# Inverting 64x64 triangular blocks from 8x8 diagonal blocks instead of 16x16

## The chip, the cores and the metric

The kernel runs on one core of a Trainium2 chip. The metric is device time in microseconds (us), the median of the runs. Below, a profile of one execution is read beside it.

## What is computed

The reference is one inference step of a single decoder layer with two branches that read one input projection: an RWKV-7 recurrence (16 heads of 64) and a causal gated mixing over 128 positions. It takes 1024 prompt tokens and 8 sequences of 8 new tokens. All is float32. The part that matters here is the recurrence, which the reference writes token by token:

```
def step(S, inp):
    r_t, w_t, k_t, v_t, a_t, b_t = inp
    Sa = jnp.einsum('bhvk,bhk->bhv', S, a_t)
    S = S * w_t[:, :, None, :] + Sa[..., None] * b_t[:, :, None, :] + v_t[..., None] * k_t[:, :, None, :]
    y = jnp.einsum('bhvk,bhk->bhv', S, r_t)
    return S, y
```

The kernel does it in chunks of 64 tokens. Within a chunk the dependence of each token on the tokens before it is a unit triangular 64x64 matrix for every head, and this matrix has to be inverted before the chunk's output and the next state can be had.

## The kernel before, in words

Four phases follow each other: `phase_front` (the first 33 of 89 column tiles of the input projection), `phase_mix` (the recurrence, and beside it the other 56 tiles of the projection), `phase_sgu` and `phase_tail`. The change lies in `phase_mix` (L520 to L1405), which in the profile runs from about 880 to 2960 us.

`phase_mix` goes over 34 items: each is one chunk of 64 tokens for half of the heads (4 pairs of heads); items 0 to 31 are the prompt, 32 and 33 the sample sequences. The loop is a pipeline written out by hand (`all_slots`, L1339): a step has ten slots, `o` from 0 to 9, and in step i the slots do the middle part of item `c` = i, the preparation of item `e` = i+1 and the output of item `d` = i-1. Every engine has its own slot function (`tensor_slot`, `vector_slot`, `scalar_slot`, `pool_slot`, `sync_slot`) and carries out its work strictly in that order; semaphores hold it back where it needs another's result. After each slot's own work every engine does a share of the background product (`Stream`, L335): 168 units, each 16 k-steps of three matmuls of 364 columns. The 2688 k-steps are spread evenly over 360 slots, 7.47 to a slot, so that a unit ends every 2.14 slots. When one ends, VectorE evacuates it and ScalarE and VectorE split the weights of the unit after next into two parts (`high`, L436, and `low`, L467); SyncE then issues the load of 1 MB of weights for four units on (L385), which waits for `low`, and the store of the result (L396).

The pattern of unit ends repeats every three steps. Counted in slots from the start of step c, units end at 0.71, 2.86, 5.0, 7.14 and 9.29 where c is a multiple of 3 (called **phase A** here), at 1.43, 3.57, 5.71, 7.86 and 10.0 in the step after it (**phase B**), and at 2.14, 4.29, 6.43 and 8.57 in the third (**phase C**). Items 14, 15 and 16 are in phases C, A and B.

The inverse of an item goes through these stages:

- Slot 0: TensorE forms the products (`t_m`, L846), VectorE masks them and writes the triangular matrices, with ones on the diagonal, to `at` (`v_at`, L867).
- `s_blocks` (L904), in SyncE's slot 1: two stores of `at` to the scratch `inv_a` in memory (L910), a wait until they have landed, and one load of the diagonal blocks alone (L914), 32 blocks of 16x16, one to a partition, in `blocks`. A row of a block is one run of 64 bytes, 512 runs in all.
- `p_inverse` (L917), in GpSimd's slot 2: 14 elimination steps of two instructions each (L925, L928), then a transposing copy (L931).
- `s_inverse` (L933), in SyncE's slot 4: a wait for that copy, two stores of the inverted blocks and of their transposes to the scratch `inv_t` (L941), a wait until they have landed, and four loads that bring the block-diagonal 64x64 matrices back as `t` and `tt` (L949), two each.
- Two levels that join the blocks to 32x32 and to 64x64, in slots 6 to 9 (`t_level` L964 and `t_grow` L980, L986 on TensorE, `v_level` L997 and `v_grow` L1006, L1009 on VectorE). A level takes 8 matmuls in `t_level`, a mask, 8 or 16 matmuls in `t_grow` and one or two additions; all but the last level have the 16. The first matmul of the first level waits for all four loads; the second level waits for the additions of the first.

TensorE carries out `t_level` ahead of what `tensor_slot` has for item `e` and ahead of the slot's background matmuls. In slot 4 it now has `t_sumsq` (L773) and background only. SyncE's slots hold, besides those named, the loads of item e+1 (`s_load`, slot 2, L652 to L656, four loads) and the store of an earlier output (`s_store`, slot 3, L667).

```
            if o == 1 and c is not None:
                s_blocks(sp, c)
            if o == 2 and e is not None and e + 1 < NSTEP:
                s_load(sp, e + 1)
            if o == 3 and d is not None and d > 0:
                s_store(sp, d - 1)
            if o == 4 and c is not None:
                s_inverse(sp, c)
```

Of the kernel before, what the change touches and what calls it, by code (L numbers as in the profile page):

```python
# [43 lines left out]
T_R, T_K, T_V, T_LR, T_GR = 0, 8, 16, 24, 25  # L44
T_U, T_VG, T_GG, T_GA, T_GB, NTILE = 33, 41, 49, 57, 73, 89
N_SHIFT = 25
BASE = 16
LEVELS = (16, 32)
RMS_EPS, LN_EPS, GN_EPS = 1e-6, 1e-5, 64e-5
DECAY = 0.6065306597126334  # L50

# [12 lines left out]
          "of_pair": HP, "to_head": P, "reset": HP * CH, "sample_reset": HP * CH,  # L64
          "rmask": BATCH, **{f"lmask{b}": CH // 2 for b in LEVELS}}


def tables():
# [21 lines left out]
    }  # L90
    for b in LEVELS:
        blk = np.arange(CH // 2)[None, :] // b
# [11 lines left out]
def after(engine, sem, n):  # L104

    if not isinstance(n, int) or n > 0:
        engine.wait_ge(sem, n)


class Scope:  # L110
# [6 lines left out]
    def sb(self, name, shape, dt=F32):  # L117
        return self.stack.enter_context(self.nc.sbuf_tensor(name, shape, dt))
# [401 lines left out]
def phase_mix(nc, a, z, rstd_dram, inv_a, inv_t, yT):  # L520
# [11 lines left out]
    with ExitStack() as stack:  # L532
        sc = Scope(nc, stack)
        sb, sem = sc.sb, sc.sem
        K = 10
        J = CH // BASE
        LANES = 2 * HP * J
# [19 lines left out]
        at, t, tt = big("at"), big("t"), two("tt", [P, HP, CH])  # L557
        pl = [big(f"p{b}") for b in LEVELS]
        blocks = sb("blocks", [LANES, 2, BASE, BASE])
        grown, upper = blocks[:, 0, :, :], blocks[:, 1, :, :]  # L560
        outer = sb("outer", [LANES, BASE, BASE])
        bkt, zz = two("bkt", [P, HP, P]), two("zz", [P, HP, P])
# [10 lines left out]
        masks, resets = (col["mask"], col["sample_mask"]), (col["reset"], col["sample_reset"])  # L573
        lmask = [col[f"lmask{b}"] for b in LEVELS]
        eps = sb("gn_eps", [P, 1])
# [36 lines left out]

        NL = len(LEVELS)
        S0 = 2 * NCHUNK
# [289 lines left out]
        def s_blocks(sp, c):  # L904
# [4 lines left out]
            for h in range(2):  # L909
# [3 lines left out]
            after(sp, inv_stored, 32 * c)  # L913
            sp.dma_start(grown, inv_a[:, 0:BASE * CH].rearrange("x (i e) -> x i e", e=CH)[:, :, 0:BASE]  # L914
                         ).then_inc(at_taken, 16)

        def p_inverse(pool, c):  # L917

            pool.wait_ge(at_taken, 16 * (c + 1))
            N = BASE - 2  # L920
            for j in range(1, BASE - 1):
                n = c * N + j
# [30 lines left out]
        def t_level(pe, c, n):  # L953

            if n >= levels(c):
                return
            b = LEVELS[n]
            if n == 0:
# [53 lines left out]
        def t_sample(pe, d):  # L1012

            pe.wait_ge(sts_loaded, 16 * (d - S0 + 1))
            pe.wait_ge(m_ready, 2 * d + 2)
            pe.wait_ge(ar_ready, 3 * d + 3)
            pe.wait_ge(ltt_ready, level_at(d + 1))
            for u in range(HP):
                for h in range(2):
                    for b in range(BATCH):  # L1020
                        e = slice(b * STEPS, (b + 1) * STEPS)
                        out = by4(LL[h])[H2[h], u, :].rearrange("p (j c) -> p j c", j=2)[:, :, e]
                        mm = pe.matmul(out, sts[H2[h], b, u, :], pb(ar, d)[H2[h], u, h:h + 2, e], start=True, stop=True)
                    if u == HP - 1:
                        mm.then_inc(xr_done, 1)
# [8 lines left out]
        def t_rhs(pe, d):  # L1034

            pe.wait_ge(zv_ready, d + 1)
            pe.wait_ge(m_ready, 2 * d + 2)
            after(pe, yn_ready, d)
            if is_sample(d):
                pe.wait_ge(xr_ready, 4 * (d - S0 + 1))  # L1040
            else:
                after(pe, st_ready, d - 1)
            out = lambda u, h: quarter(BB[h], LO)[H2[h], u, :]
            for u in range(HP):
                for h in range(2):
                    if is_sample(d):
                        pe.matmul(out(u, h), xr[:, u, 0, :], ident[:, H2[h]], start=(u == 0), stop=False)
                    else:
                        pe.matmul(out(u, h), pb(ar, d)[H2[h], u, 1, :], pb(st, d)[H2[h], u, :], start=(u == 0), stop=False)
            for u in range(HP):  # L1050
                for h in range(2):
                    mm = pe.matmul(out(u, h), pb(m, d)[:, u, h, A_AT[h], :], pb(zz, d)[:, u, H2[h]], start=False,
                                   stop=(u == HP - 1))
                    if u == HP - 1:
                        mm.then_inc(x_done, 1)
# [139 lines left out]
        def tensor_slot(pe, o, c, e, d, od):  # L1195
            if d is not None:
                if od == -1 and is_sample(d):
                    t_sample(pe, d)
                if od == 0:
                    t_rhs(pe, d)  # L1200
                if od == 1:
                    t_u(pe, d)
                if od == 2:
                    t_y(pe, d)
                for b in states_in(d, od):
                    t_state(pe, d, b)
                if od == 3:
                    t_mean(pe, d)
                if od == 5:
                    t_var(pe, d)  # L1210
            if c is not None:
                if o == 0:
                    t_m(pe, c)
                    t_values(pe, c)
                if o == 1:
                    t_bkt(pe, c)
                if o >= 6:
                    (t_level if o % 2 == 0 else t_grow)(pe, c, o // 2 - 3)
            if e is not None:
                if o == 2:  # L1220
                    t_lowrank(pe, e)
                if o == 4:
                    t_sumsq(pe, e)
                if o == 6:
                    t_bonus(pe, e)

        def vector_slot(dve, o, c, e, d, od):
            if d is not None:
                if od == 2 and is_sample(d):
                    v_sample_y(dve, d)  # L1230
                if od == 0 and not is_sample(d):
                    v_decay(dve, d, 0)
                for b in states_in(d, od):
                    if is_sample(d):
                        v_decay(dve, d, b)
                    v_state(dve, d, b)
                if od == 3:
                    v_center(dve, d)
                if od == 6:
                    v_rs(dve, d)  # L1240
                    v_scale(dve, d)
            if c is not None:
                if o == 0:
                    v_mask(dve, c)
                    v_at(dve, c)
                    v_wc(dve, c)
                if o >= 6:
                    (v_level if o % 2 == 0 else v_grow)(dve, c, o // 2 - 3)
            if e is not None:
                if o == 2:  # L1250
                    v_bias(dve, e)
                if o == 3:
                    v_scan(dve, e)
                if o == 4:
                    v_k(dve, e)
                if o == 5:
                    v_norm(dve, e)
                if o == 6:
                    v_kk(dve, e)
                if o == 7:  # L1260
                    v_a(dve, e)
                    v_r(dve, e)
                if o == 8:
                    v_b(dve, e)
# [35 lines left out]
        def pool_slot(pool, o, c, e, d, od):  # L1300
            if e is not None and o == 0:
                p_kk(pool, e)
            if c is not None:
                if o == 0:
                    p_weigh(pool, c)
                    p_bonus(pool, c)
                if o == 2:
                    p_inverse(pool, c)
            if e is not None:
                if o == 3:  # L1310
                    p_cum1(pool, e)
                if o == 4:
                    p_clamp(pool, e)
                if o == 5:
                    p_rk(pool, e)
                if o == 6:
                    p_k(pool, e)
            if d is not None and od == 7:
                p_out(pool, d)

        def sync_slot(sp, o, c, e, d, od):
            if o == 1 and c is not None:
                s_blocks(sp, c)
            if o == 2 and e is not None and e + 1 < NSTEP:
                s_load(sp, e + 1)
            if o == 3 and d is not None and d > 0:
                s_store(sp, d - 1)
            if o == 4 and c is not None:
                s_inverse(sp, c)
            if o == 6 and c is not None:  # L1330
                s_gate(sp, c)
                if c == S0 - 1:
                    s_state(sp, S0)
            if o == 9 and d is not None and is_sample(d):
                s_states(sp, d)
                if d == S0:
                    s_state(sp, S0 + 1)
# [657 lines left out]
```

## Time and profile before

| | |
|---|---|
| median of 3 runs | 3932.84 us (3932.67 to 3936.29) |
| the profiled execution's own time | 3924.76 us |
| its span, first to last instruction | 3922.8 us |
| mean granted clock of TensorE | 0.945 of full speed |
| busy share of the span: PE, DVE, ACT, POOL | 90%, 44%, 28%, 21% |

PE is TensorE, DVE VectorE, ACT ScalarE, POOL GpSimd, SP SyncE; an engine's name with a q is its instruction queue where it issues a DMA. All DMAs that SyncE issues go into one hardware queue, which is served by 16 DMA engines. TensorE's clock is granted at one of two levels, 2.4 and 1.2 GHz: 1.00 and 0.50 in the profile's column PEclk, and between them where a stretch holds both.

### The profile page before, as it was taken

Reading aid. Unit: us, or ns where it says so; the run is one execution under the profiler, and the core shown is the slowest. Engines: PE = TensorE matmul, PEld = TensorE weight load, DVE = VectorE, ACT = ScalarE, POOL = GpSimd, SP = SyncE. Lnnn points to the kernel's source line nnn. Section 1 sums busy time; section 2 is a strip of 40 time slices with the busy share of each in tenths; the row PEclk is TensorE's granted clock in tenths of the full one; section 3 lists DMA queues with packets and bytes.
Section 4 is the critical chain, followed back from the end, with each engine's and each line's share of the span. In section 5 each row is a group of like instructions: output and inputs, shape, how many; then the busy total and the mean of one; then the engine's idle time right before and its main releaser. Section 6 shows DMA issues by size and latency. Waiting matters only on the chain. (4 is left out here: it accounts for less than half of the span.)

```text
span 3922.8 us, 60565 instructions
## 1 busy us (share of the span) xinstructions
PE 3520.7 (90%) x25742; PEld 3393.1 (86%) x25742; DVE 1733.5 (44%) x2100; ACT 1108.7 (28%) x1294; POOL 841.8 (21%) x1494
## 2 busy tenths in 40 slices
PE   8999999968999898898989888898977599999998
PEld 7999999968888787788888787788975499999998
DVE  6333332224544444444444444444422554554563
ACT  2000000013333343333333333333322443333432
POOL 0000000002332332323332323323312201202102
PEclk9999999988999998899999999999978799999999
DMA  4111111134444444434434443444434355455564
GB/s 155 69 70 74 67 66 67 63 114 120 125 121 120 124 122 136 120 114 126 132 114 128 120 134 116 126 115 126 140 97 180 122 166 178 166 195 184 177 213 140
DMA packets 338448, 494.35 MB, mean 126 GB/s; under 512 B 219762, under 2 KB 282754, under 8 KB 306308
## 3 DMA queue, kind: packets, MB, share of 16 engines
q1 hardware_dynamic: 325364, 460.64, 37.8%
q10 hardware_dynamic: 12240, 28.77, 1.9%
q8 instruction: 204, 3.34, 0.3%
q0 software_dynamic: 576, 1.08, 0.1%
q14 instruction: 64, 0.52, 0.0%
HBM read 412.49 MB, written 77.90 MB: 125 GB/s over the span
## 5 line engine op out<-in xcount | busy, mean ns | idle before, releaser
L510 PE MATMUL st_acc<-st_xh,st_wh 128*128 128x364 f32 (+1 forms) x2688 | 957.9, 356 | 23.2 <-DVE st_wl L470 23.2
L510 PE MATMUL st_acc<-st_xh,st_wl 128*128 128x364 f32 (+1 forms) x2688 | 904.5, 337 | 0.0
L510 PE MATMUL st_acc<-st_xl,st_wh 128*128 128x364 f32 (+1 forms) x2688 | 901.6, 335 | 0.0
L440 ACT ACTIVATE st_wh<-st_raw 128x2048 fp32r<-128x2048 f32 x168 | 321.5, 1914 | 855.9 <-PE st_acc L510 848.6
L510 PEld LDWEIGHTS st_acc<-st_xh,st_wh 128*128 128x128 f32 x2688 | 527.1, 196 | 35.6 <-issue 23.4
L510 PEld LDWEIGHTS st_acc<-st_xh,st_wl 128*128 128x128 f32 x2688 | 526.3, 196 | 5.3
L510 PEld LDWEIGHTS st_acc<-st_xl,st_wh 128*128 128x128 f32 x2688 | 523.9, 195 | 0.0
L470 DVE TENSOR_TENSOR st_wl<-st_raw,st_wh 128x2048 fp32r<-128x2048 f32 x168 | 391.0, 2327 | 249.8 <-ACT st_wh L440 249.8
L175 PE MATMUL fr_acc<-fr_xh,fr_wh 128*128 128x364 f32 x1584 | 354.8, 332 | 1.5 <-issue 1.5
L175 PE MATMUL fr_acc<-fr_xl,fr_wh 128*128 128x364 f32 x1584 | 349.2, 328 | 0.0
L175 PE MATMUL fr_acc<-fr_xh,fr_wl 128*128 128x364 f32 x1584 | 349.1, 328 | 0.0
L925 POOL TENSOR_TENSOR outer<-blocks 32x14 f32<-32x14 f32 (+6 forms) x476 | 172.6, 363 | 703.2 <-DMA blocks<-inv_a 668.5
L1753 ACT ACTIVATE tl_wh<-tl_raw 128x2048 fp32r<-128x2048 f32 x96 | 184.1, 1918 | 396.1 <-PE tl_acc L1903 395.1
L175 PEld LDWEIGHTS fr_acc<-fr_xh,fr_wh 128*128 128x128 f32 x1584 | 276.2, 188 | 5.8 <-issue 2.4
L1903 PE MATMUL tl_acc<-tl_xh,tl_wh 128*128 128x384 f32 (+1 forms) x768 | 254.0, 331 | 30.3 <-DVE tl_wl L1813 23.3
L175 PEld LDWEIGHTS fr_acc<-fr_xl,fr_wh 128*128 128x128 f32 x1584 | 275.3, 188 | 0.0
L175 PEld LDWEIGHTS fr_acc<-fr_xh,fr_wl 128*128 128x128 f32 x1584 | 274.7, 188 | 0.0
L297 DVE TENSOR_TENSOR fr_stage<-fr_acc,fr_rstd 128x1092 f32<-128x1092 f32 x33 | 42.8, 1296 | 519.2 <-PE fr_acc L175 519.1
L1813 DVE TENSOR_TENSOR tl_wl<-tl_raw,tl_wh 128x2048 fp32r<-128x2048 f32 x96 | 220.1, 2292 | 95.5 <-ACT tl_wh L1753 95.5
L1903 PE MATMUL tl_acc<-tl_mh,tl_wh 128*128 128x384 f32 (+1 forms) x768 | 250.3, 326 | 3.7 <-DVE tl_part L1828 2.5
L1903 PE MATMUL tl_acc<-tl_xl,tl_wh 128*128 128x384 f32 (+1 forms) x768 | 252.0, 328 | 0.0
L1903 PE MATMUL tl_acc<-tl_xh,tl_wl 128*128 128x384 f32 (+1 forms) x768 | 252.0, 328 | 0.0
(213 smaller groups left out, 5000.1 us busy)
## 6 DMA issues: line engine op xcount, KB each, us to landing
st_raw<-in_w_in SPq DMA_DIRECT2D x168, 1024.0 KB, 5.4
tl_raw<-in_w_proj SPq DMA_DIRECT2D x48, 1024.0 KB, 5.1
tl_raw<-in_w_out SPq DMA_DIRECT2D x48, 1024.0 KB, 4.9
fr_raw<-in_w_in SPq DMA_DIRECT2D x33, 1024.0 KB, 4.8
z<-st_stage SPq DMA_DIRECT2D x168, 182.0 KB, 5.5
z<-fr_stage ACTq DMA_DIRECT2D x33, 548.0 KB, 2.7
tl_gate<-z SPq DMA_DIRECT2D x64, 192.0 KB, 2.5
zrk<-z SPq DMA_DIRECT2D x68, 128.0 KB, 3.0
```

Source lines behind the costliest of these rows:

```text
L175: mm = pe.matmul(self.acc[s][:, c, 0:NCH], w[s][:, k * P:(k + 1) * P], x[:, kx, c * NCH:(c + 1) * NCH], start=(k == 0 and w is self.wh and ...
L297: dve.tensor_tensor(pieces(zs), gm.sums(s), pieces(rstd[:, :]), MUL).then_inc(gm.evacuated[s], 1)
L440: self.nc.scalar.activation(self.wh[u % 2][:, :], self.raw[u % 2][:, :], ACT.Copy).then_inc(self.hi_ready, 1)
L470: dve.tensor_tensor(self.wl[u % 2][:, :], self.raw[u % 2][:, :], self.wh[u % 2][:, :].bitcast(F32), SUB).then_inc(self.lo_ready, 1)
L510: mm = pe.matmul(self.acc[s][:, w], wt[s][:, k * P:(k + 1) * P], x[:, k, w], start=(k == 0 and wt is self.wh and x is self.xh), stop=(k == ...
L925: pool.tensor_tensor(outer[:, 0:j, j + 1:BASE], grown[:, 0:j, j:j + 1].broadcast_to(shape), grown[:, j:j + 1, j + 1:BASE].broadcast_to(sha ...
L1753: nc.scalar.activation(tl.wh[s][:, :], tl.raw[s][:, :], ACT.Copy).then_inc(tl.hi_ready, 1)
L1813: dve.tensor_tensor(tl.wl[s][:, :], tl.raw[s][:, :], tl.wh[s][:, :].bitcast(F32), SUB).then_inc(tl.lo_ready, 1)
L1903: mm = pe.matmul(tl.acc[s][j][:, w], wt[s][:, k * P:(k + 1) * P], x[:, k, w], start=(k % (KT if is_out(u) else KH) == 0 and wt is tl.wh an ...
```

## The change

The diagonal blocks become 8x8: 64 of them, on 64 partitions, in runs of 32 bytes, again 512 runs. GpSimd has 6 elimination steps instead of 14. A third level, which joins 8x8 to 16x16, is put ahead of the two; the levels take slots 4 to 9. On SyncE `s_blocks` goes from slot 1 to 0, `s_store` from 3 to 1 and `s_inverse` from 4 to 2, there behind `s_load`; GpSimd's `p_inverse` goes from slot 2 to 1. A mask table of 32 columns and one more buffer for the masked products come with the third level.

```diff
-BASE = 16
-LEVELS = (16, 32)
+BASE = 8
+LEVELS = (8, 16, 32)
...
-                if o >= 6:
-                    (t_level if o % 2 == 0 else t_grow)(pe, c, o // 2 - 3)
+                if o >= 4:
+                    (t_level if o % 2 == 0 else t_grow)(pe, c, o // 2 - 2)
...
-                if o >= 6:
-                    (v_level if o % 2 == 0 else v_grow)(dve, c, o // 2 - 3)
+                if o >= 4:
+                    (v_level if o % 2 == 0 else v_grow)(dve, c, o // 2 - 2)
...
-                if o == 2:
+                if o == 1:
                     p_inverse(pool, c)
...
-            if o == 1 and c is not None:
+            if o == 0 and c is not None:
                 s_blocks(sp, c)
             if o == 2 and e is not None and e + 1 < NSTEP:
                 s_load(sp, e + 1)
-            if o == 3 and d is not None and d > 0:
+            if o == 1 and d is not None and d > 0:
                 s_store(sp, d - 1)
-            if o == 4 and c is not None:
+            if o == 2 and c is not None:
                 s_inverse(sp, c)
```

## Rows read from the trace of the kernel before

**Rows 1.** TensorE's waits, 900 to 2900 us: total, times, longest.

```profile
PE bank L964 <- DMA tt<-inv_t: 214.9, 32, 12.1
```

**Rows 2.** Timeline of item 15 (phase A): start, duration, engine, line; idle before.

```profile
1799.76 0.87 DVE L867 TENSOR_TENSOR at<-m,tab 64x256 f32<-64x256 f32 x2
...
1806.25 0.33 SPq L385 DMA_DIRECT2D st_raw<-in_w_in  x1
...
1818.09 0.59 PE L773 MATMUL bank<-sq,tab 128*128 128x256 f32 x2
...
1837.24 1.06 PE L964 MATMUL bank<-t,at 64*64 64x32 f32 x16 [10.63 <-DMA tt<-inv_t]
```

**Rows 3.** Timeline of item 16 (phase B).

```profile
1862.65 1.27 SPq L910 DMA_DIRECT2D inv_a<-at  x2
...
1868.09 0.20 POOL L925 TENSOR_TENSOR outer<-blocks 32x14 f32<-32x14 f32 x1 [15.13 <-DMA blocks<-inv_a]
...
1872.02 0.34 SPq L385 DMA_DIRECT2D st_raw<-in_w_in  x1
...
1874.03 0.92 SPq L652 DMA_DIRECT2D zrk<-z  x2
...
1880.15 0.59 PE L773 MATMUL bank<-sq,tab 128*128 128x256 f32 x2
...
1884.14 1.68 SPq L941 DMA_DIRECT2D inv_t<-blocks  x2
...
1889.77 1.26 SPq L949 DMA_DIRECT2D t<-inv_t  x2
...
1894.61 1.06 PE L964 MATMUL bank<-t,at 64*64 64x32 f32 x16 [5.97 <-DMA tt<-inv_t]
```

**Rows 4.** Timeline of item 14 (phase C).

```profile
1757.69 0.20 POOL L925 TENSOR_TENSOR outer<-blocks 32x14 f32<-32x14 f32 x1 [15.09 <-DMA blocks<-inv_a]
...
1758.25 0.22 POOL L925 TENSOR_TENSOR outer<-blocks 32x26 f32<-32x26 f32 x1
...
1766.77 0.59 PE L773 MATMUL bank<-sq,tab 128*128 128x256 f32 x2
...
1770.12 0.85 SPq L941 DMA_DIRECT2D inv_t<-blocks  x2
...
1772.40 1.26 SPq L949 DMA_DIRECT2D t<-inv_t  x2
...
1776.91 0.65 PE L964 MATMUL bank<-t,at 64*64 64x32 f32 x16 [1.61 <-DMA tt<-inv_t]
```

**Rows 5.** Stretches of 10 us after each of 32 waits; third last column: PEclk.

```profile
959.40:969.40 10.00, 9.99 (x85) 9.47 (x86) 3.25 (x9) 0.95 (x1) 0.62 (x1) 0.79 0.34 125
...
2774.00:2784.00 10.00, 10.00 (x82) 9.49 (x83) 3.02 (x8) 0.00 (x0) 1.70 (x4) 0.72 0.70 234
```

**Rows 6.** TensorE's timeline, item 14's first `t_grow` and second `t_level`.

```profile
1782.13 0.66 PE L980 MATMUL bank<-p,tt 64*64 64x32 f32 x16
...
1783.18 0.43 PE L510 MATMUL st_acc<-st_xh,st_wh 128*128 128x364 f32 x1
...
1786.87 0.66 PE L964 MATMUL bank<-t,at 64*64 64x32 f32 x16
1787.46 0.44 PE L510 MATMUL st_acc<-st_xh,st_wh 128*128 128x364 f32 x1
```

**Rows 7.** One us of item 16's step; last columns: PEclk, DMA share, GB/s.

```profile
1879.10:1880.10 1.00, 1.00 (x8) 1.00 (x7) 0.29 (x1) 1.00 (x1) 0.83 (x3) 1.00 0.08 18
```

**Rows 8.** VectorE's timeline in item 14's step.

```profile
1770.91 2.40 DVE L470 TENSOR_TENSOR st_wl<-st_raw,st_wh 128x2048 fp32r<-128x2048 f32 x1 [1.47 <-ACT st_wh L440]
1773.23 1.74 DVE L787 RECIPROCAL rn<-rn 128x256 f32<-128x256 f32 x1
```

**Rows 9.** DMA issues by line: count, KB each, median us from issue to landing.

```profile
t<-inv_t SPq DMA_DIRECT2D x68, 64.0 KB, 2.4
...
blocks<-inv_a SPq DMA_DIRECT2D x34, 32.0 KB, 1.9
```

## The prediction

> **What bounds the kernel now.** I read TensorE's waits over the recurrence phase first. One line makes up nearly all of them: the first matmul of the first level waits for the loads of `t` and `tt` in 32 of 32 prompt items, 214.9 us in all [rows 1]. Then I laid the timelines of three neighbouring steps side by side, because unit ends repeat every three steps. The wait is 10.63 us in phase A, 5.97 in B and 1.61 in C [rows 2 to 4]; eleven A, eleven B and ten C items at these values would make 199 us, so the three stand well for the rest. Last I looked at the clock behind each wait. In the 10 us after it PEclk is below 1.00 in most items; such a stretch loses (1 - PEclk) x 10 us of work, 2.1 in the first and 2.8 in the last of 32 rows, 65 us over all of them [rows 5]. So 280 us hang on when `t` and `tt` arrive. Everything else in these steps lies beside TensorE's queue.
>
> **The new deadline.** The first level goes from slot 6 to slot 4, where `t_sumsq` now starts the slot: 1818.09 in item 15, 1880.15 in item 16, 1766.77 in item 14 [rows 2 to 4]. TensorE was ready for slot 6 at 1837.24 - 10.63 = 1826.61 in A, so the deadline comes 8.5 us earlier, likewise in B and C. The loads must gain more than that to gain anything.
>
> **The new arrival.** GpSimd: a pair of instructions takes 0.56 us (start to next start), so six take 3.4; from the first instruction to the stores of `s_inverse` it was 12.4 us for 14 pairs and the copy, 0.89 a pair, hence at most 5.3 for six [rows 4]. I take 4.0, nearer the small end, since the long figure holds the copy and stray long instructions.
>
> - Phase C: `s_blocks` is not held up by SyncE's order, so GpSimd starts at 1757.69 as before. It ends at 1761.7; the stores and the wait for them take 2.28 (1770.12 to 1772.40), the loads to the first matmul 4.51: 1768.5 [rows 4]. **Wait 1.7.**
> - Phase A: `at` is done at 1800.63 [rows 2]. In slot 0 `s_blocks` goes out at once; from it to GpSimd's first instruction B shows 5.44 us [rows 3], so GpSimd runs from 1806.1 to 1810.1. But SyncE then issues the 1 MB weight load, at 1806.25 as before (it waits for `low`) [rows 2], the result's store, `s_store` and `s_load`, and only then `s_inverse`, so its stores stand behind all that data. In B the same set, from the weight load at 1872.02, left the queue quiet only at 1879.10, 7.1 us later [rows 3, 7]. So A's queue clears at 1813.3; 1.4 for the stores (2.28 less 0.85 of issuing [rows 4]) and 4.6 for the loads, between the 4.51 and 4.84 shown [rows 3, 4], give 1819.4. **Wait 1.3.**
> - Phase B: `s_blocks` gains nothing, since SyncE was already waiting for `at`. The weight load at 1872.02 and `s_load` at 1874.03 [rows 3] stay ahead of `s_inverse`; GpSimd is done before. 1879.1 + 1.4 + 4.6 = 1885.1. **Wait 5.0.**
>
> So B and C move with their deadline, and only A gains. Waits: 11 x 1.3 + 11 x 5.0 + 10 x 1.7 = 86 us. The clock: B's rows lose 2.4 on the mean [rows 5], 26 us; of three waits under 2 us one lost 1.7, so 0.6 for each A and C item, 12 us. Left of the 280: **124**.
>
> **What is added.** One level with all its matmuls: `t_level` holds TensorE 0.59 us (1786.87 to 1787.46), `t_grow` 1.05 (1782.13 to 1783.18) [rows 6]; 1.64 x 32 = **52 us**, all on TensorE's path. Three durations of 0.66, 1.98 an item, are the upper bound [rows 6], half of 1.64 the lower, if the breaks that slots 4 and 5 already have were shared. On VectorE the second level's mask now stands in slot 6 behind two reciprocals of 1.74 and, where a unit ends in slot 5, a `low` of 2.40 [rows 8]; the long wait in that slot used to cover them. The unit at 5.71 in phase B is the only one that ends there: its `low` and one reciprocal, about 6 us with the evacuation ahead of them, run past a slot of 5.2 (1776.91 to 1782.13 [rows 4, 6]). I take 0.7 us in 11 items, **8 us**; none and twice a reciprocal (38 us) are the ends.
>
> At no cost: `s_blocks` in slot 0 ends its last wait near 1804.2 in A (1800.63 + 5.44 - 1.9 for the load [rows 9]), before the weight load may go. `s_inverse` in slot 2 holds the weight load of C's unit at 2.14 by some 2 us; those weights are needed two units (22 us) later. `s_store` waits for work of the step before. GpSimd's work for the next item comes free earlier. Were these covers gone, each would show as a wait of TensorE on the split weights, 2 us in ten C items, 20 us.
>
> **Sum.** 280 - 124 - 52 - 8 = 96 us. The profiled execution took 3924.8, so 3829; the median of the runs stands 8.1 higher, so **3837 us**.
>
> **Rule against row.** Phase B shows what a full queue does: stores issued at 1884.14 are waited for until 1889.77, 5.6 us, against 2.28 in C [rows 3, 4]. [...]
>
> **The rivals.**
>
> - *The queue does not hold the stores back* (they take 2.28 everywhere). Then SyncE reaches `s_inverse` about 4.2 us after the weight load (B: 2.0 to `s_load` [rows 3], its four issues the rest), A's wait is 0 and B's 3.0: 36 us less waiting and some 15 less at the low clock, **3786 us**. For it: C. Against it: B. Chance 0.13.
> - *The queue holds every item as it holds B*, slower than before. A and C then also wait 5.0 and lose 2.4: 32 x 7.4 = 237, with 60 of added work 297 against 280, **3950 us**. It decides from (280 - 60) / 32 = 6.9 us an item, wait and clock loss together. For it: the moved stores stand behind `s_load` in all phases. Against: C has no weight load between `at` and `s_inverse`. Chance 0.09.
> - *Runs of 32 bytes are slower than runs of 64.* No row shows them. Half the bytes a run could take less time, or, with as many runs as before, no less. 64 KB in long runs lands in 2.4 us, 32 KB in short ones in 1.9 [rows 9], so I take no change. If the stages came 2 us later: 64 us, and 1.8 more clock loss in 21 items, 38: **3939 us**; 1 us gives 3892. Chance 0.09 in all.
> - *The change does not do what it says*: the first level waits for something else than these loads. All 32 waits name them [rows 1]. About **3933 us**, chance 0.03.
>
> **How the numbers follow.** Forecast 0.66. Its own range: arrivals 1.5 us earlier in each phase (46 us, clock 12) and no wait on the mask give 3771; arrivals 1.5 us later (48, clock 23), the added work at its upper bound (11) and the mask worse by 10 give 3929. The ends hardly meet, and what is above 3900 belongs mostly to the rivals, so the range is 3770 to 3900; it takes in the first rival. 0.2% is 7.9 us, about what a measurement tells from no change. Faster: 0.66 + 0.13 + 0.04 of the 32-byte case = 0.83. Same: 0.03 of that case and the 0.03 that change nothing = 0.06. Slower: 0.09 + 0.02 = 0.11.
>
> **What would show it.** Right: in TensorE's waits the line on `tt` falls from 214.9 to some 86 us, with 1 to 2 us in A and C and about 5 in B; A's steps shorten by about 10 us, B's and C's hardly move; TensorE has 32 x 24 more small matmuls; PEclk stays at 1.00 behind A's waits. Wrong: waits in A as long as in B (second rival), B's under 3 us (first rival), more than 2 us from the blocks' load to its landing (third), or a new line in which TensorE waits for the masked products or for the split weights.

## The result, and the profile after

| | before | after |
|---|---|---|
| median of the runs measured together, us | 3934.57 (3932.67 to 3936.61) | 3907.58 (3905.2 to 3910.82) |
| profiled execution, own time / span, us | 3924.76 / 3922.8 | 3908.4 / 3906.7 |
| mean granted clock | 0.945 | 0.954 |

The ratio of after to before is 0.9937, with a 95% interval of 0.9925 to 0.995: 0.6% faster, by 27 us where 96 were forecast. 3907.6 lies above the range of 3770 to 3900. The profiled execution of before took 10 us less than this median, that of after 1 us more, so between the two traces there are only 16 us; the working below goes from trace to trace.

The page of after, engines (busy us, share, instructions) and TensorE's clock over 40 slices:

```profile
PE 3580.6 (92%) x27278; PEld 3433.5 (88%) x27278; DVE 1760.7 (45%) x2197; ACT 1109.5 (28%) x1294; POOL 585.8 (15%) x950
...
PEclk9999999988999999899999999999988799999999
```

TensorE's waits in the recurrence phase, after (total, times, longest), to be read against [rows 1]:

```profile
PE bank L964 <- DMA tt<-inv_t: 124.5, 32, 8.6
PE bank L980 <- DVE p L997: 11.4, 11, 1.0
```

The wait on the loads fell from 214.9 to 124.5 us, but the forecast had 86, and all 32 items still wait. The second line is new: TensorE waits for a mask of VectorE. Now the same three steps. After, timeline of item 15 (phase A), against [rows 2]:

```profile
1803.52 0.87 DVE L867 TENSOR_TENSOR at<-m,tab 64x256 f32<-64x256 f32 x2
...
1810.01 0.34 SPq L385 DMA_DIRECT2D st_raw<-in_w_in  x1
...
1811.43 1.78 SPq L652 DMA_DIRECT2D zrk<-z  x2
1813.25 0.66 SPq L654 DMA_DIRECT2D v_pad<-z  x1
1814.24 1.96 SPq L656 DMA_DIRECT2D zlr<-z  x1
1816.32 2.06 SPq L941 DMA_DIRECT2D inv_t<-blocks  x2
1820.25 1.25 SPq L949 DMA_DIRECT2D t<-inv_t  x2
...
1824.65 1.06 PE L964 MATMUL bank<-t,at 64*64 64x32 f32 x16 [2.63 <-DMA tt<-inv_t]
```

The weight load goes out 5.62 us after the end of `at` (1804.39 to 1810.01), exactly as before. But the four issues of `s_load` then keep SyncE from 1811.43 to 1816.20, 4.77 us (2.88 in item 16, phase B), and the stores, too, take 2.06 us to issue. After, item 16, against [rows 3]:

```profile
1869.64 0.34 SPq L385 DMA_DIRECT2D st_raw<-in_w_in  x1
...
1871.09 1.42 SPq L652 DMA_DIRECT2D zrk<-z  x2
1872.55 0.88 SPq L654 DMA_DIRECT2D v_pad<-z  x1
1873.47 0.50 SPq L656 DMA_DIRECT2D zlr<-z  x1
1874.07 1.57 SPq L941 DMA_DIRECT2D inv_t<-blocks  x2
1878.02 1.25 SPq L949 DMA_DIRECT2D t<-inv_t  x2
1882.42 0.90 PE L964 MATMUL bank<-t,at 64*64 64x32 f32 x16 [4.46 <-DMA tt<-inv_t]
```

After, item 14 and then item 20 (both phase C), against [rows 4]:

```profile
1756.94 0.59 SPq L914 DMA_DIRECT2D blocks<-inv_a  x1
...
1763.07 1.26 SPq L941 DMA_DIRECT2D inv_t<-blocks  x2
1765.89 1.25 SPq L949 DMA_DIRECT2D t<-inv_t  x2
1770.27 0.66 PE L964 MATMUL bank<-t,at 64*64 64x32 f32 x16 [2.13 <-DMA tt<-inv_t]
...
2095.97 0.19 POOL L925 TENSOR_TENSOR outer<-blocks 64x6 f32<-64x6 f32 x1 [16.53 <-DMA blocks<-inv_a]
...
2098.92 2.29 DVE L470 TENSOR_TENSOR st_wl<-st_raw,st_wh 128x2048 fp32r<-128x2048 f32 x1 [1.51 <-ACT st_wh L440]
2099.05 2.23 POOL L928 TENSOR_TENSOR blocks<-blocks,outer 64x6 f32<-64x6 f32 x1
...
2108.94 1.06 PE L964 MATMUL bank<-t,at 64*64 64x32 f32 x16 [5.17 <-DMA tt<-inv_t]
```

In item 14 the stores need 2.82 us from issue to the loads behind them (1763.07 to 1765.89), where the bigger ones of before needed 2.28. In item 20 one GpSimd instruction, which otherwise takes 0.2 us, takes 2.23 and ends with a `low` of VectorE, the subtraction that gives the second part of the weights (2101.28 and 2101.21), and TensorE waits 5.17 us.

Over the phase: A items mostly wait 1.5 to 3.2 us, together 30.1; B items 4.3 to 5.6, together 53.1; C items 2.0 to 2.5 in five, 4.9 to 5.7 in items 2, 5 and 20, and 6.00 and 8.56 in items 11 and 23, together 41.3. Steps of A became shorter (62 to 56 us, where about 10 us were to go); those of B grew from 58 to 60, those of C from 52 to 53, or to 59 where the wait is long.

The clock behind a wait, of after, for item 6 (A, wait 1.54), item 14 (C, 2.13) and item 15 (A, 2.63). Each stretch of 10 us starts 0.25 us before the wait ends; the third last column is PEclk:

```profile
1297.08:1307.08 10.00, 9.75 (x85) 9.29 (x86) 2.48 (x5) 5.90 (x8) 3.19 (x5) 0.83 0.28 112
...
1770.02:1780.02 10.00, 9.75 (x94) 9.28 (x95) 6.50 (x9) 4.48 (x5) 2.86 (x4) 1.00 0.46 145
...
1824.40:1834.40 10.00, 9.75 (x85) 9.13 (x86) 2.49 (x5) 4.83 (x7) 2.85 (x4) 0.83 0.29 114
```

Wherever the time lost to the low clock is given below, it is (1 - PEclk) x 10 us from the end of each wait on, as in [rows 5], summed over all waits on the loads: 65 us before, 66.0 after (21.0 in A, 26.8 in B, 18.2 in C).

### The profile page after: what moved, and what is told of

Read it like the earlier page. It is cut to its first block and busy times, and to the rows that moved or that the text cites. A ratio compares the mean times of both kernels' runs of the same rounds, so it can differ in the third digit from the quotient of the medians.

```text
span 3906.7 us, 63222 instructions
## 1 busy us (share of the span) xinstructions
PE 3580.6 (92%) x27278; PEld 3433.5 (88%) x27278; DVE 1760.7 (45%) x2197; ACT 1109.5 (28%) x1294; POOL 585.8 (15%) x950
## 5 line engine op out<-in xcount | busy, mean ns | idle before, releaser
L297 DVE TENSOR_TENSOR fr_stage<-fr_acc,fr_rstd 128x1092 f32<-128x1092 f32 x33 | 42.7, 1295 | 519.2 <-PE fr_acc L175 519.2
L478 DVE TENSOR_TENSOR st_stage<-st_acc,st_rstd 128x364 f32<-128x364 f32 (+1 forms) x168 | 89.9, 535 | 371.9 <-PE st_acc L510 371.5
```

Of the source, the lines that this page charges most:

```text
L297: dve.tensor_tensor(pieces(zs), gm.sums(s), pieces(rstd[:, :]), MUL).then_inc(gm.evacuated[s], 1)
L478: dve.tensor_tensor(self.stage[u % 2][:, w], self.acc[u % 2][:, w], self.rstd[:, self.cols(u // self.nt)], MUL).then_inc(self.evacuated, 1)
```

## The experiments

The theory at this point: the order alone would gain much; the earlier deadline gives most of it back; and what is left of the waits comes from SyncE's full queue (A, B) and from transfers and GpSimd instructions that became slower (C). The rivals are named in the expectations. The experiments ran on three chips. Beside them the kernel before had medians of 3921.6 to 3924.1 us; kernels of different chips are compared by their ratios to it, or from trace to trace where it is said.

### The two halves of the change, each alone

**order_only**: the kernel before with the new order of SyncE and GpSimd, nothing else.

```diff
-                if o == 2:
+                if o == 1:
                     p_inverse(pool, c)
...
-            if o == 1 and c is not None:
+            if o == 0 and c is not None:
                 s_blocks(sp, c)
...
-            if o == 3 and d is not None and d > 0:
+            if o == 1 and d is not None and d > 0:
                 s_store(sp, d - 1)
-            if o == 4 and c is not None:
+            if o == 2 and c is not None:
                 s_inverse(sp, c)
```

> The kernel before with the moves in SyncE's and GpSimd's order alone: blocks stay 16x16, two levels in slots 6 to 9. Theory (deadline): the third level gave back what the order gained, since it asks for the loads two slots (8.5 us) earlier. With the old deadline at slot 6 the loads come in time in phases A and B (from the trace before: GpSimd 8.8 to 21.2 us into the step, stores 2.3, loads 4.6, so 28.1 against 29.5; up to 1 us of wait in A where a long GpSimd instruction falls in) and 2 us late in C, as before. Waits on the loads about 40 us in all instead of 214.9, clock loss about 10 instead of 65: 3690 to 3740 us. Rival (small blocks): GpSimd's 14 elimination steps keep the loads late, the order alone gains little: 3880 to 3930 us, waits on the loads over 150 us.

Measured: 3719.7 us, ratio 0.9487 (0.9472 to 0.9501). TensorE's waits in this kernel:

```profile
PE bank L964 <- DMA tt<-inv_t: 39.8, 12, 5.4
...
PE bank L980 <- DVE p L997: 11.1, 14, 1.1
```

As expected, A waits only in the first item and B once; the clock loses 19.5 us behind waits (about 10 were expected) where before lost 65. This is 204 us better than before, and by the ratios 4.5% better than after (0.9487 / 0.9937 = 0.955).

**blocks_only**: after with the four moves undone, so 8x8 blocks and three levels from slot 4 in the old order.

```diff
-            if o == 0 and c is not None:
+            if o == 1 and c is not None:
                 s_blocks(sp, c)
...
-            if o == 2 and c is not None:
+            if o == 4 and c is not None:
                 s_inverse(sp, c)
```

(and `p_inverse` and `s_store` back likewise)

> 8x8 blocks and three levels from slot 4, SyncE's and GpSimd's order as before. Theory (deadline): the loads come at about 32, 35 and 29 us into the step in phases A, B and C, against a deadline of 21, so waits of about 11, 14 and 9 us, some 370 us in all, plus 65 us of added matmuls: 4100 to 4200 us, slower than the kernel before. Rival (small blocks): GpSimd's shorter elimination is what the gain came from, so this is still faster than before: 3890 to 3930 us.

Measured: 4182.6 us, ratio 1.0661 (1.0643 to 1.0679), as expected. There are 380.0 us of waits on the loads, 32 times, up to 14.1. By itself this half costs 259 us (1.0661 x 3923.9 less 3923.9). With the 204 of the moves that would make a loss of 55; that both together still gain is because the moves are worth more where the deadline is earlier, (1.0661 - 0.9937) x 3923.9 = 284 us.

### How the gain of the order is shared out

**blocks_move** (before with `s_blocks` in slot 0 and `p_inverse` in slot 1 only) and **inverse_move** (before with `s_inverse` in slot 2, `s_store` in slot 1, `p_inverse` in slot 1 only):

```diff
-            if o == 1 and c is not None:
+            if o == 0 and c is not None:
                 s_blocks(sp, c)
```

```diff
-            if o == 4 and c is not None:
+            if o == 2 and c is not None:
                 s_inverse(sp, c)
```

> The kernel before with only the first move: s_blocks from SyncE's slot 1 to 0 (s_store and s_inverse stay in slots 3 and 4). Theory (each phase has its own hindrance in SyncE's order): this frees phase A, where s_blocks stood behind a weight load; A's wait falls from 10.3 to about 2.6 us, B (6.3) and C (2 to 5) stay: waits on the loads about 135 us, 3825 to 3850 us. Rival (only the sum of the moves counts, s_inverse is what holds the loads): A's wait stays over 7 us, 3890 us or more.

> The kernel before with only the second move: s_inverse from slot 4 to 2 and s_store from 3 to 1 (s_blocks stays in slot 1). Theory: this frees phase B, where the inverse's stores stood behind a weight load; B's wait falls from 6.3 us to 0, A stays near 10, C as before: waits about 145 us, 3830 to 3860 us. Rival: s_inverse in slot 2 holds SyncE while GpSimd works, the later weight loads are late and TensorE waits for the split weights: no faster than 3900 us.

Measured: 3853.2 us, ratio 0.9817 (0.9798 to 0.9837), and 3849.9 us, ratio 0.9804 (0.9783 to 0.9825). TensorE's waits in blocks_move, then in inverse_move:

```profile
PE bank L964 <- DMA tt<-inv_t: 146.7, 32, 6.9
```

```profile
PE bank L964 <- DMA tt<-inv_t: 147.1, 22, 11.7
```

The first came out 3 us above what was expected: A keeps 3.3 to 5.3 us of wait, mostly 3.7 to 4, not 2.6, and B keeps its 6. The second came out as expected: B's wait is gone in all items but one and A's stays at 10.5. So A needs the first move and B the second, and what A keeps goes only with both (order_only): alone they gain 71 and 74 us, together 204.

### The deadline by itself

**early_deadline**: order_only with its two levels in slots 4 to 7 instead of 6 to 9; blocks of 16x16.

```diff
-                if o >= 6:
-                    (t_level if o % 2 == 0 else t_grow)(pe, c, o // 2 - 3)
+                if o >= 4:
+                    (t_level if o % 2 == 0 else t_grow)(pe, c, o // 2 - 2)
```

(the same on VectorE)

> order_only with its two levels in slots 4 to 7 instead of 6 to 9: the earlier deadline alone, with 16x16 blocks and no third level. Deadline theory: the loads arrive at 26 to 28 us in phases A and B and 31 in C, against 21 and 20.5, so waits of about 6, 7 and 10 us, some 250 us, and 75 us of clock loss: 3950 to 4010 us. Rival: the loads come earlier when they are asked for earlier, or TensorE makes the time up in slots 8 and 9: under 3850 us.

Measured: 3985.2 us, ratio 1.0153 (1.0132 to 1.0175), with 244.2 us of waits in 32 items, as expected:

```profile
PE bank L964 <- DMA tt<-inv_t: 244.2, 32, 12.4
```

Two slots cost order_only 261 us by the ratios, 258 between the traces (3724.2 to 3982.5), more than the order had gained. Against this kernel the shorter GpSimd part of after pays: 244.2 less 124.5 us of waits and 79.1 less 66.0 of clock make 133 us. The traces differ by 74 (3982.5 to 3908.4), which leaves 59 for the third level, 1.8 us an item.

**small_late**: order_only with 8x8 blocks, but only the levels 16 and 32, still in slots 6 to 9. Left out is the joining of 8x8 blocks to 16x16, so the inverse lacks those parts.

```diff
-BASE = 16
+BASE = 8
```

> order_only with 8x8 blocks and two levels in slots 6 to 9: small blocks without the earlier deadline and without the third level. Left out: the joining of 8x8 to 16x16, so the inverse lacks those parts. Deadline theory: the loads arrive at 23 to 27 us against 29, no waits in any phase, so order_only less its 40 us of waits and 19 of clock loss: 3650 to 3672 us. Rival: transfers in runs of 32 bytes keep some waits: 3680 us or more.

Measured: 3662.6 us, ratio 0.933 (0.9313 to 0.9347), as expected. No first level waits for the loads any more; of the new waits only the mask is left:

```profile
PE bank L980 <- DVE p L997: 11.5, 11, 1.1
```

The traces of small_late and after differ by 246 us (3662.4 to 3908.4). That is the whole price of the third level with its two slots: 124.5 of waits, 66.0 of clock behind them, and 55 that are left for the level itself, 1.7 us an item.

### What holds the loads back: SyncE's queue in A and B

**loads_behind**: after with `s_load` put behind `s_inverse` in slot 2.

```diff
-            if o == 2 and e is not None and e + 1 < NSTEP:
-                s_load(sp, e + 1)
...
             if o == 2 and c is not None:
                 s_inverse(sp, c)
+            if o == 2 and e is not None and e + 1 < NSTEP:
+                s_load(sp, e + 1)
```

> The changed kernel with the four loads of the next item issued behind the inverse's stores and loads in slot 2 instead of ahead of them. Theory (queue): those loads stand ahead of the stores in SyncE's queue and cost SyncE's issue time. Phase A's wait falls from 2.6 to under 0.5 us, B's from 4.8 to about 3, C's stays near 2 to 5; with the clock loss some 60 us less: 3835 to 3870 us. Rival: the stores wait for the 1 MB weight load alone, or for their own landing; waits stay within 0.5 us of those of the changed kernel: 3895 to 3915 us.

Measured: 3834.8 us, ratio 0.9776 (0.9762 to 0.9791), at the lower edge.

```profile
PE bank L964 <- DMA tt<-inv_t: 74.4, 30, 6.8
```

A waits 0 to 1.1 us in all but the first item (item 15: 0.34), B 2.6 to 3.7 (item 16: 2.87); C still waits 1.9 to 2.6, three of its items 5.0 to 6.8. 50 us of waits and 34 of clock (66.0 to 32.0) make 84, and the traces differ by 79. So in A and B it is what stands ahead of `s_inverse` on SyncE and in its queue, and in C it is something else. The run moves SyncE's issuing and the data in the queue together; it does not tell them apart.

### What holds C back: smaller runs, and VectorE

SyncE's issues for item 14 in order_only (16x16), then in small_late (8x8), which has the same order and the same slots:

```profile
1665.68 0.33 SPq L914 DMA_DIRECT2D blocks<-inv_a  x1
...
1680.01 0.86 SPq L941 DMA_DIRECT2D inv_t<-blocks  x2
1682.31 1.26 SPq L949 DMA_DIRECT2D t<-inv_t  x2
```

```profile
1637.48 0.59 SPq L914 DMA_DIRECT2D blocks<-inv_a  x1
...
1643.42 1.26 SPq L941 DMA_DIRECT2D inv_t<-blocks  x2
1646.24 1.25 SPq L949 DMA_DIRECT2D t<-inv_t  x2
```

Issuing takes 0.26 and 0.40 us longer, and the stores reach their end 2.82 us after the first issue instead of 2.30. The median from issue to landing in after (KB each, then us), which is 1.9 us for both with 16x16 blocks:

```profile
inv_t<-blocks SPq DMA_DIRECT2D x68, 16.0 KB, 2.6
...
blocks<-inv_a SPq DMA_DIRECT2D x34, 16.0 KB, 2.3
```

Half the bytes, as many runs but half as long, on twice the partitions, are slower: about 0.4 us in the load and 0.5 in the stores, 0.9 an item. The runs don't separate the length of a run from the number of partitions.

**low_split**: after with VectorE's `low` cut into four instructions of 512 columns (its lines from L471 on move down by three).

```diff
-            dve.tensor_tensor(self.wl[u % 2][:, :], self.raw[u % 2][:, :], self.wh[u % 2][:, :].bitcast(F32),
-                              SUB).then_inc(self.lo_ready, 1)
+            for n in range(4):
+                part = slice(n * KT * P // 4, (n + 1) * KT * P // 4)
+                sub = dve.tensor_tensor(self.wl[u % 2][:, part], self.raw[u % 2][:, part],
+                                        self.wh[u % 2][:, part].bitcast(F32), SUB)
+            sub.then_inc(self.lo_ready, 1)
```

> The changed kernel with VectorE's subtraction of 128x2048 that gives the low weight part (2.29 us) cut into four of 512 columns. Theory (port): a GpSimd instruction that starts beside this subtraction lasts until its end, 2.2 us instead of 0.2; that puts the stores 3 us late in some phase C items. With pieces of 0.6 us the waits of 5 to 6 us in items 2, 5 and 20 fall to about 2 to 3, some 15 us of wait and 8 of clock: 3875 to 3895 us. Rival: the long instructions have another cause and stay; 3905 to 3915 us, or slower by the overhead of the pieces.

Measured: 3906.15 us (3894.62 to 3915.32), ratio 0.9951 (0.9933 to 0.9969): the expected gain did not come. The mechanism did. One line of the elimination (duration in ns, least, median, longest), in after and in low_split:

```profile
L925 POOL TENSOR_TENSOR outer<-blocks x204: 192/202/2333, 930.3 to 2847.4; 64x6 f32<-64x6 f32 x34, 64x12 f32<-64x12 f32 x34, 64x10 f32<-64x10 f32 x34
```

```profile
L928 POOL TENSOR_TENSOR outer<-blocks x204: 192/202/740, 929.9 to 2843.8; 64x6 f32<-64x6 f32 x34, 64x12 f32<-64x12 f32 x34, 64x10 f32<-64x10 f32 x34
```

The long instruction follows the length of VectorE's: 2.33 beside one of 2.29 us, 0.74 beside one of 0.685. The Trainium skill, "SBUF — State Buffer", section "Who interferes with whom", says that a VectorE instruction with two SBUF inputs contends with a GpSimd instruction that reads SBUF, over a pair of ports that is held as an exclusive lock; these two rows agree. The waits of items 2, 5 and 20 fell from 4.89, 5.67 and 5.17 to 2.37, 3.87 and 2.44. But the pieces take 2.74 us in place of 2.29, and VectorE's masks come later:

```profile
PE bank L967 <- DMA tt<-inv_t: 118.1, 32, 7.6
PE bank L983 <- DVE p L1000: 13.7, 11, 1.3
```

6.4 us less on the loads, 2.3 more on the mask and 0.8 more at the low clock (66.0 to 66.8) leave some 3 us, less than the runs can tell.

**order_low_split**: the same edit on order_only.

> order_only with VectorE's subtraction in four pieces. Of order_only's 39.8 us of waits on the loads nearly all lie in phase C, where GpSimd's elimination runs into that subtraction. If the port theory holds, the long GpSimd instructions shrink by 1.6 us each and the waits by about 15 to 20 us, the clock loss by some 8: 3690 to 3712 us. Rival: as in low_split the pieces' overhead takes it back, or more: 3715 to 3735 us.

Measured: 3724.7 us, ratio 0.9492 (0.9474 to 0.951); order_only had 0.9487. This expectation missed and its rival held:

```profile
PE bank L967 <- DMA tt<-inv_t: 27.3, 11, 5.9
PE bank L983 <- DVE p L1000: 23.6, 21, 1.3
```

12.5 us less on the loads and 12.5 more on the mask. With the loads in time, VectorE's slot is the next to be late.

### The price of a level's matmuls

**level_twice**: order_only with the first level's 8 + 16 matmuls issued twice, one set behind the other.

```diff
-            for u in range(HP):
+            for again in range(2 if n == 0 else 1):
+                for u in range(HP):
...
-            if n < levels(c) - 1:
+            last = 1 if n == 0 else 0
+            for again in range(last + 1):
+                if n < levels(c) - 1:
```

> The kernel with 16x16 blocks and the new order (order_only), with the matmuls of the first level, 8 of t_level and 16 of t_grow, issued twice into the same place: the output is the same. It prices a third level's matmuls on TensorE without its earlier deadline. From the changed kernel's step lengths I work out 65 us in all, 2.05 us an item; the prediction had 1.64, 52 us. Theory: all of it lies on TensorE's path, 52 to 66 us, less up to 11 us that TensorE now waits for the masked products: 3761 to 3786 us against order_only's 3720. Rival: it lies beside other work, under 20 us.

Measured: 3762.4 us, ratio 0.9585 (0.9566 to 0.9603), 42.7 us over order_only, the lower edge; by the ratios, since the two ran on different chips, it is 38 us. The wait on the mask fell from 11.1 to 5.6 and the wait on the loads rose to 41.7, so the matmuls alone cost (38 + 5.5 - 1.9) / 32 = 1.3 us an item; steps without a wait grew by 1.0 to 1.4. A level that stands in two slots of its own cost 1.7 to 2.1 (below). The difference may go to breaking into the background products at two more places; no run shows that.

## Why the prediction was wrong

The sum of the prediction and of the trace, in us:

| term | predicted | after |
|---|---|---|
| waits on the loads, A | 14 | 30.1 |
| B | 55 | 53.1 |
| C | 17 | 41.3 |
| low clock behind them | 38 | 66.0 |
| third level | 52 | 61.7 (what is left of the difference) |
| mask | 8 | 11.4 |
| against the 280 of before | -96 | -16 |

The 61.7 is 1.9 us an item. Against early_deadline and small_late the same remainder is 59 and 55. Two steps of A without any low clock give 2.1 us more than in small_late, wait taken off (54.18 - 2.46 - 49.62 for item 18, 53.60 - 2.24 - 49.23 for item 30), which would be 67. So the level costs 1.7 to 2.1 us an item; how much of this the clock's accounting shifts is open.

**Right.** What bounds the kernel, and that the first level's loads are the whole of it: small_late, in which they come in time, has no such wait and takes 6.7% less than before. That the deadline moves by 8.5 us and takes most of the gain away. That the full queue holds the stores back in B (55 predicted, 53.1 found), against the first rival, in which A would wait 0 and B 3.0; loads_behind shows these waits, but only once `s_load` is out of the way. In B the agreement is not luck: from the weight load to the loads of `t` 8.48 us were forecast (1872.02 to 1880.5), and item 16 took 8.38 (1869.64 to 1878.02). The low clock behind B's waits, 26 us, came out at 26.8. The mask wait stands where it was put, 1.03 us in 11 items instead of 0.7. Weights held up by the moved stores cost TensorE nothing that the waits show. A wait on the masked products stands among the signs of being wrong, though the sum itself holds 8 us of it; that sign decides nothing.

**The steps that failed**, in the order of their size:

- *"of three waits under 2 us one lost 1.7, so 0.6 for each A and C item."* Ten of the eleven A items ran behind the wait at a clock of 0.67 to 0.83 in the 10 us of the view, item 15 in the rows above among them; so did six of the ten C items. Together A and C lost 39 us where 12 were taken. Three rows were too few. "PEclk stays at 1.00 behind A's waits" is the sign that was to show this, and it failed.
- *C: "ten C items at these values", 1.7 us each.* One C item (14) was taken to stand for ten, and it was the mildest kind. The sign was on record: C waited 32.2 us in the kernel before, not ten times 1.61, and that is the whole difference between the 199 us that the three rows make and the 214.9 of [rows 1]. Of the 24 us that C came out above the forecast, items 11 and 23 hold 11, items 2, 5 and 20 another 11, and the other five not 3.
  - Items 11 and 23 are not the change's: there twelve loads of new inputs (L390) keep SyncE busy ahead of `s_blocks`. They waited 5.51 and 6.10 us before, and 5.11 and 5.42 in order_only.
  - Items 2, 5 and 20: *"I take 4.0, ... since the long figure holds the copy and stray long instructions"*, "at most 5.3". GpSimd took 3.6 to 3.9 us in A and in the five mild C items, but 5.7 to 6.1 in items 2, 5, 11, 20 and 23, where an instruction met `low`; TensorE then waits 2 to 3 us more. B's items mostly have the long instruction too (5.67 us in item 16), but there SyncE comes to the stores later still.
  - The five others: *"the stores and the wait for them take 2.28"*, and with the 32-byte runs *"I take no change"*. The third rival was partly true, 0.9 us an item, of which GpSimd's 3.66 us in place of 4.0 hid a third in item 14.
- *A: "A's queue clears at 1813.3; 1.4 for the stores."* Read from the end of `at`, the loads of `t` were to go out after 14.1 us and went after 15.9. The step took over B's "same set" and counted the queue's data, not SyncE's own time: the issues of `s_load` took 4.77 us where B's item 16 has 2.88, so that the stores were issued about when the queue should have been clear, and took 2.06 us to issue where 0.85 was assumed. Why A's issues take longer than B's is open.
- *The level at 1.64.* Its bound of 1.98 was the nearer end: issued back to back the matmuls cost some 1.3, in slots of their own 1.7 to 2.1.

The errors went to one side. Two of them (A and C) have one source, loads that arrive later than was worked out. The low clock hangs on the same waits, but not on their length alone: 1.54 us lost 1.7 (item 6), 2.13 lost nothing (item 14). The forecast's own upper end, 3929 for arrivals 1.5 us later, would have held the result; the range was cut at 3900.

So the gain went like this, from trace to trace. The moves are worth 201 us on the kernel as it was. The third level takes two slots, which costs that order 258 us; the shorter elimination returns 133 of waits and clock; 59 are left for the level itself. The four make the 16 us between the traces (17 after rounding), and they must, since the last is what was left over. Moves alone, with blocks of 16x16, are the best of the complete kernels here (3719.7 us).

## What to carry to other kernels

Price a stage that is inserted ahead of a deadline by the slack it takes, not by its instructions: here two slots cost some 260 us and the stage itself about 60. When a change bundles a reordering with a new algorithm, run the reordering alone first; here it was the whole gain. And take a wait's size from all items of the pattern, since one transfer or one instruction of another engine made three kinds of wait out of one phase.

## What had not been expected of the hardware

- SyncE's own issuing time varies. The four loads of `s_load` took it 4.3 to 6.0 us in A (all but the first item), 2.5 to 3.0 in B, and 2.1 to 3.4 in C, where no weight load had gone out in the 7 us before; the load of `zlr` alone took 1.96 in item 15 and 3.45 in item 9, against 0.50 in items 11 and 16. A full queue is the likely reason, but B has a weight load as closely ahead as A, and no run tests it alone.
- Transfers of half the bytes became slower: 32 KB in runs of 64 bytes on 32 partitions landed in 1.9 us, 16 KB in runs of 32 bytes on 64 partitions in 2.3 to 2.6, and one such load took 0.59 us to issue instead of 0.33. The Trainium skill, "DMA: Bandwidth & Descriptors", section "Anatomy of one DMA — SWDGE (gpsimd) path", fits about 2.0 us plus bytes over 436 GB/s to DMAs issued from GpSimd. SyncE issues the ones here, so the fit does not speak of them; carried over, as an estimate, it would give the smaller one 2.04 us and make it the quicker of the two, which these rows do not show.
- The granted clock falls behind waits as short as 1.54 us (item 6) and stays at its higher level behind 2.13 (item 14). TensorE had been busy up to both. What tells these apart is open.
